# adaLN modulation slabs: output channels on partitions and an accumulating VectorE product instead of partial sums and one-column TensorE products

### What does this kernel compute?

```python
def trunk_layer(x, cvec, ctx, lb, lp):
    ...
    mod = jax.nn.silu(cvec) @ w_mod + b_mod
    sh1, sc1, g1, sh2, sc2, g2 = jnp.split(mod[..., None, :], 6, axis=-1)
    h = rms_norm(x, n1) * (1 + sc1) + sh1
    mix, ctx_out = token_mixer(h, ctx, lb, w_in, a_qn, a_kn, b_qn, b_wq, b_kvn, b_wkv, c_on, w_branch, w_out)
    x = x + g1 * mix
    h = rms_norm(x, n2) * (1 + sc2) + sh2
    x = x + g2 * hier_moe(h, wg, bg, we, be, e_gate, e_up, e_down)
    return x, ctx_out
```

### What does the change do?

The seventeen slabs are laid out with output channels on partitions: 128 channels by 1024 inputs, four such blocks to a slab. The two conditioning vectors, after silu, are written to HBM once as a row, and three times in each layer ScalarE's queue loads that row to all 128 partitions (8 KB each, 1 MB), each time to a place in the shared region that is free just then. One VectorE instruction then multiplies 128 x 1024 weights by the row and sums along the free axis into one column of `mod`; eight of them make a slab, with a wait after each, and one more adds the bias. TensorE's one-column products, their PSUM banks and the separate bias step `gap_done` in the middle of the gates are gone. The places of the gaps stay.

```diff
-        sums_of = {}
...
+        cond_row = early[0:2 * KT, 0, 0:P]
+        cond_dram = nc.dram_tensor("cond_rows", (2 * KT, P), F32).ap()
+        cond_home = (Kl_at, Kl_at, 4 * T)
+
+        def stage_of(name):
+
+            return {"fb0": 0, "fb1": 1}.get(name[:3], 2)
+
+        def cond_all(stage):
+
+            return region[:, cond_home[stage]:cond_home[stage] + 2 * D]
+
+        def cond_scratch(stage):
+
+            return region[:, cond_home[stage] + 2 * D:cond_home[stage] + 3 * D]
+
+        def cond_loaded(l, stage):
+
+            return dma_cond, 16 * (3 * l + stage + 2)
+
+        def mod_ready(l, i):
+
+            return freed_by(("mod", l, i)) if (l, i) < (0, TURNED) else made("mod_summed", ("ready", l, i))
...
TensorE
-            def modulation(l, i):
-
-                key = ("mod", l, i)
-                ps, reader = take(key)
-                if reader:
-                    pe.wait_ge(*reader)
-                pe.wait_ge(*made("mod_summed", (l, i)))
-                for c in range(4):
-                    for g in range(2):
-                        mm = nc.tensor.matmul(ps[:, 2 * c + g:2 * c + g + 1], lhsT=sums_of[l, i][:, g, c * P:(c + 1) * P],
-                                              rhs=con[:, ONES:ONES + 1], start=True, stop=True)
-                mm.then_inc(*fills(key))
...
                     for c in range(2):
                         project(l, f"qc{hh}", c, ("qc", l, hh, c), last=(c == 1))
-                        gap(l, f"fb{hh}{c}")
...
ScalarE
             nc.scalar.activation(cv[:, :], cv[:, :], ACT.Silu).then_inc(*signal("cond", 0))
+            nc.scalar.activation(cond_row, cond_row, ACT.Silu).then_inc(*signal("cond", 1))
+            sc.wait_ge(*made("cond", 1))
+            sc.dma_start(cond_dram, cond_row).then_inc(dma_cond, 16)
+
+            def cond_load(l, stage):
+
+                src = cond_dram.rearrange("a b -> (a b)").unsqueeze(0).broadcast_to([P, 2 * D])
+                sc.wait_ge(*(cond_loaded(l, stage - 1) if l or stage else (dma_cond, 16)))
+                sc.dma_start(cond_all(stage), src).then_inc(dma_cond, 16)
...
+            sc.wait_ge(dma_cond, 16)
             first_copy(0)
...
(after the last attention unit)
+                cond_load(l, 0)
...
+                def recurred(hh):
+
+                    for tag in "fb":
+                        sc.wait_ge(*made(f"kr_{tag}", (l, hh, TT - 1)))
+                        sc.wait_ge(*made("kept", (l, hh, TT - 1, len(LEVELS), tag)))
+                    sc.wait_ge(*full(("U", l, hh, TT - 1)))
+
                 for hh in range(2):
+                    if hh:
+                        recurred(0)
+                        cond_load(l, 1)
...
+                recurred(1)
+                cond_load(l, 2)
                 sc.wait_ge(*made("oc_sum", (l, 1)))
...
VectorE
-            def sum_modulation(l, i):
-
-                n = 4 * P
-                w, sums = W(l, f"m{i}").rearrange("p (k n) -> p k n", k=KT), sums_of[l, i]
-                ve.wait_ge(*loaded(l, f"m{i}"))
-                for k in range(KT):
+            def dot_modulation(l, name, ml, i):
+
+                stage = stage_of(name)
+                w = W(ml, f"m{i}").rearrange("p (c k) -> p c k", c=4)
+                if stage == 1:
+                    for tag in "fb":
+                        ve.wait_ge(*made("kept", (l, 0, TT - 1, len(LEVELS), tag)))
+                ve.wait_ge(*cond_loaded(l, stage))
+                ve.wait_ge(*loaded(ml, f"m{i}"))
+                for c in range(4):
                     for g in range(2):
-                        if k == 0:
-                            ins = V.tensor_scalar(sums[:, g, 0:n], w[:, k, 0:n], cv[:, 2 * k + g:2 * k + g + 1], None, ALU.mult)
-                        else:
-                            ve.wait_ge(*made("mod_partial", (l, i, k - 1, g)))
-                            ins = V.scalar_tensor_tensor(sums[:, g, 0:n], w[:, k, 0:n], cv[:, 2 * k + g:2 * k + g + 1], sums[:, g, 0:n], ALU.mult, ALU.add)
-                        ins.then_inc(*signal("mod_partial", (l, i, k, g)))
-                tally.also("mod_summed", (l, i))
+                        V.scalar_tensor_tensor(cond_scratch(stage), w[:, c, :], 1.0, cond_all(stage)[:, g * D:(g + 1) * D], ALU.mult, ALU.mult,
+                                               accum_out=mod[:, ml, 4 * i + c, g:g + 1]).then_inc(*signal("mod_summed", (ml, i, c, g)))
+                        ve.wait_ge(*made("mod_summed", (ml, i, c, g)))
+                tally.also("mod_summed", (ml, i))
+                m = mod[:, ml, 4 * i:4 * i + 4, :]
+                V.tensor_tensor(m, m, par[:, ml, BM + 4 * i:BM + 4 * i + 4].unsqueeze(2).broadcast_to([P, 4, 2]), ALU.add)\
+                 .then_inc(*signal("mod_summed", ("ready", ml, i)))
...
                     for c in range(4):
                         if c in (0, 2):
                             gap(l, f"fb{hh}{c // 2}")
-                        if c == 3:
-                            gap_done(l, f"fb{hh}0")
-                            gap_done(l, f"fb{hh}1")
                         ve.wait_ge(*freed_by(("fb", l, hh, c)))
...
SyncE
-                             (fing[:, :], A["fing"])):
+                             (fing[:, :], A["fing"]), (cond_row, A["cr"])):
                 sp.dma_start(dst, src).then_inc(dma_con, 16)
...
Layout of a slab
-            s = rows(x["w_mod"][l][:, n * 512:(n + 1) * 512])
+            w = x["w_mod"][l][:, n * 512:(n + 1) * 512]
+            s = rows(w) if (l, n) < (0, TURNED) else w.T.reshape(4, P, D).transpose(1, 0, 2).reshape(P, -1)
```

More of the change, by code:

```diff
@@ L49 @@
 N_BRANCH = 3
-NCDMA = 5
+NCDMA = 6
 NCACHE = 4
@@ L306, in program @@
         Ql = [part([P, 4, P]) for _ in LEVELS]
+        Kl_at = at[0]
         Kl = [None] + [part([P, 4, P]) for _ in LEVELS]
@@ L353, in program @@
         dma_cache = sem("dma_cache")
+        dma_cond = sem("dma_cond")
         dma_state = sem("dma_state")
@@ L382, in program @@
         fill = {(hh, tt): [(hh, j) for j in range(3 * tt, min(3 * tt + 3, KT))] for hh, tt in batches}
[L385 to L389, removed]
-        sums_of = {}
[L391 to L397, removed]
-                else:
-                    i = ("gc", "g2", "g5", "o0", "o1").index(gap)
-                    sums_of[key] = sums_in(region[:, 4 * T + (i % 4) * n_sums:4 * T + (i % 4 + 1) * n_sums])
+        cond_row = early[0:2 * KT, 0, 0:P]
[11 more added lines that the diff above has]
+            return freed_by(("mod", l, i)) if (l, i) < (0, TURNED) else made("mod_summed", ("ready", l, i))
         FILL_STEPS = {3: (0, 1, 2, 3, 5), 2: (0, 2, 4)}
@@ L831, in dve_short @@
                  .then_inc(*signal("ysum" + W_, t))
-            ve.wait_ge(*freed_by(("mod", l, NMOD - 1)))
+            ve.wait_ge(*mod_ready(l, NMOD - 1))
             rows_out(PAIRS - 1)
@@ L1356, in _ @@
                     merge(l, 2, j)
[L1357 to L1360, removed]
                 for j in range(KT):
@@ L1369, in _ @@
                     gemm(("out", l, j), ps[:, 0:T], [(w[:, k, :], tmp[:, k, :]) for k in range(KT)])
-                    if j == 1:
-                        gap(l, "g5")
                     if j % 4 == 3:
                         closes(("out", l, j))
-                        gap(l, f"o{j // 4}")
                 norm(l, 2)
@@ L1478, in _ @@
             nc.scalar.activation(cv[:, :], cv[:, :], ACT.Silu).then_inc(*signal("cond", 0))
+            nc.scalar.activation(cond_row, cond_row, ACT.Silu).then_inc(*signal("cond", 1))
[5 more added lines that the diff above has]
+                sc.dma_start(cond_all(stage), src).then_inc(dma_cond, 16)
             sc.wait_ge(*made("lbmax", 0))
-            nc.scalar.activation(lbw[:, 2:4, :], lbw[:, 0:2, :], ACT.Exp).then_inc(*signal("lbexp", 0))
+            nc.scalar.activation(lbw[:, 2:4, :], lbw[:, 0:2, :], ACT.Exp).then_inc(*signal("cond", 2))
+            sc.wait_ge(dma_cond, 16)
             first_copy(0)
@@ L1733, in std_used @@
                 tally.also("std_used", nrec[0] - 1)
-            def sum_modulation(l, i):
-                n = 4 * P
-                w, sums = W(l, f"m{i}").rearrange("p (k n) -> p k n", k=KT), sums_of[l, i]
-                ve.wait_ge(*loaded(l, f"m{i}"))
-                for k in range(KT):
-                    for g in range(2):
-                        if k == 0:
-                            ins = V.tensor_scalar(sums[:, g, 0:n], w[:, k, 0:n], cv[:, 2 * k + g:2 * k + g + 1], None, ALU.mult)
-                        else:
-                            ve.wait_ge(*made("mod_partial", (l, i, k - 1, g)))
-                            ins = V.scalar_tensor_tensor(sums[:, g, 0:n], w[:, k, 0:n], cv[:, 2 * k + g:2 * k + g + 1], sums[:, g, 0:n], ALU.mult, ALU.add)
-                        ins.then_inc(*signal("mod_partial", (l, i, k, g)))
-                tally.also("mod_summed", (l, i))
+            def dot_modulation(l, name, ml, i):
[7 more added lines that the diff above has]
```

(19 more changed lines are left out.)

### Where does the old version spend its time?

How to read it: one execution, slowest core, us unless ns; L and a number is a source line. 1 busy time by engine, 2 the same in 40 slices (tenths; PEclk the granted TensorE clock), 3 DMA queues, 4 the chain that set the end, 5 groups by cost and what they waited for, 6 DMA issues and landing times.

```text
span 1761.2 us, 25868 instructions
## 1 busy us (share of the span) xinstructions
PE 1645.7 (93%) x10314; PEld 948.0 (54%) x10314; DVE 815.8 (46%) x1820; ACT 443.2 (25%) x1029; POOL 253.5 (14%) x334
## 2 busy tenths in 40 slices
PE   5999999999999979999789999999999997999995
PEld 2655555655555645544356565566555664545443
DVE  2556746767565531101236685567675543011123
ACT  2245423322310031111122661332332003111102
POOL 0010007426300000000001000461560000000000
PEclk9999999999999989999999999999999998999998
DMA  9362042141344629999923400414214661699992
GB/s 394 135 233 109 7 182 82 73 191 49 128 201 155 263 90 408 429 427 427 415 86 123 171 1 31 192 49 155 114 45 197 239 272 63 277 419 428 427 427 94
DMA packets 30655, 361.45 MB, mean 205 GB/s; under 512 B 4312, under 2 KB 5688, under 8 KB 7872
## 3 DMA queue, kind: packets, MB, share of 16 engines
q1 hardware_dynamic: 26560, 341.29, 47.5%
q0 software_dynamic: 3104, 12.13, 2.0%
q10 hardware_dynamic: 864, 6.29, 0.9%
HBM read 352.42 MB, written 15.24 MB: 209 GB/s over the span
## 4 chain that ended last, share of the span: by engine, by line
PE 83%; DMA 8%; DVE 6%; issue 3%; ACT 1%; SPq 0%; DVEq 0%; ACTq 0%
PE bank L980 45%; PE bank L575 10%; DMA sb_slabs<-in_W 8%; PE bank L604 5%; PE bank L546 5%; PE bank L1125 3%; PE bank L1298 2%; PE bank L1244 2%; PE bank L1038 2%; PE bank L1227 1%; PE bank L1064 1%; PE bank L1385 1%; DVE sb_arena L440 1%; PE bank L1333 1%; DVE sb_arena L445 1%
## 5 line engine op out<-in xcount | busy, mean ns | idle before, releaser
L980 PE MATMUL bank<-sb_arena,sb_slabs 128*128 128x384 f32 (+1 forms) x1960 | 668.9, 498 | 5.1 <-ACT sb_arena L1664 5.1
L980 PEld LDWEIGHTS bank<-sb_arena,sb_slabs 128*128 128x128 f32 x1960 | 371.4, 193 | 257.0 <-issue 24.5
L1746 DVE SCALAR_TENSOR_TENSOR sb_arena<-sb_slabs,sb_cv,sb_arena 128x512 f32<-128x512 f32 x238 | 159.1, 744 | 0.0
L2096 POOL DMA_INDIRECT ybuf<-sb_tmp,sb_idx x12 | 11.9, 988 | 734.7 <-ACT sb_arena L696 734.7
L575 PE MATMUL bank<-sb_slabs,sb_arena 128*64 128x512 f32 x512 | 112.4, 594 | 4.7 <-DMA sb_slabs<-in_W 4.7
L575 PE MATMUL bank<-sb_arena 128*64 128x512 f32 x512 | 112.4, 594 | 0.3 <-issue 0.3
L546 PEld LDWEIGHTS bank<-sb_arena 128*128 128x128 f32 x768 | 91.3, 200 | 18.0 <-issue 11.4
L546 PE MATMUL bank<-sb_arena 128*128 128x128 f32 x768 | 94.3, 285 | 6.4 <-DVE sb_arena L748 6.4
L435 POOL TENSOR_TENSOR sb_arena<-sb_arena 64x256 f32<-64x256 f32 x84 | 70.1, 835 | 196.0 <-DVE sb_arena L1924 190.4
L1722 DVE RECIPROCAL sb_arena<-sb_arena 128x384 f32<-128x384 f32 x22 | 56.1, 2550 | 86.1 <-ACT sb_arena L1458 86.1
L1624 ACT ACTIVATE sb_arena<-sb_arena 64x256 f32<-64x256 f32 x168 | 70.7, 421 | 80.7 <-DVE sb_arena L440 70.9
(11 more groups left out here) (231 smaller groups left out, 1840.6 us busy)
## 6 DMA issues: line engine op xcount, KB each, us to landing
sb_slabs<-in_W SPq DMA_DIRECT2D x108, 2048.0 KB, 12.8
sb_arena<-in_W SPq DMA_DIRECT2D x48, 2048.0 KB, 17.4
ybuf<-in_W POOLq DMA_DIRECT2D x6, 1024.0 KB, 9.1
sb_slabs<-in_W SPq DMA_DIRECT2D x6, 1024.0 KB, 8.1
sb_arena<-ybuf ACTq DMA_DIRECT2D x6, 1024.0 KB, 19.0
sb_slabs<-in_W SPq DMA_DIRECT2D x2, 1152.0 KB, 8.8
sb_xT<-in_xT SPq DMA_DIRECT2D x1, 1536.0 KB, 11.5
out_y<-sb_arena SPq DMA_DIRECT2D x2, 768.0 KB, 3.3
```

What stands on the lines that cost most here:

```text
L980: mm = nc.tensor.matmul(out, lhsT=w, rhs=a, start=(i == 0), stop=(i == n - 1))
L1746: ins = V.scalar_tensor_tensor(sums[:, g, 0:n], w[:, k, 0:n], cv[:, 2 * k + g:2 * k + g + 1], sums[:, g, 0:n], ALU.mult, ALU.add)
```

### What were the times without the change?

| What | Value |
|---|---|
| time, median of three runs (lowest, highest) | 1764.87 us (1761.93, 1766.01) |
| the profiled execution's own time, and its span | 1762.96 us, 1761.2 us |
| TensorE matmuls, busy | 1645.7 us, 93% of the span |
| VectorE, busy | 815.8 us, 46% |
| ScalarE, busy | 443.2 us, 25% |
| DMA, mean | 205 GB/s |
| chain that ended last | PE 83%, DMA 8%, DVE 6%, issue 3% |

### Did it help?

New time over old: 0.9877, so faster.

The kernel after takes 1740.8 us, median of four runs (1737.66 to 1742.95), against 1763.4 us before (1757.15 to 1766.01, four runs). The ratio is 0.9877, with a 95% interval from 0.9860 to 0.9894: faster by 21.7 us, give or take 3. The span of the profiled execution is 1739.3 us.

The account below looks back on a forecast made before the run. TensorE was taken to set the pace where the change acts; 15.1 us less about 1 us, plus 10.8 us, made about 25 us of gain, less 3 us allowed, hence 1743 us, range 1736 to 1756.

Parts of the forecast that it names:

- 1.68 us for each of nine slabs in merge and output projections, 15.1 us, less about 1 us: Merge and output projections, both layers: removing TensorE's one-column products gains 15.1 us, less about 1 us beside the residual.
- 2.7 us in each half of the recurrence: Recurrence: projection ends 1.7 us earlier and gates no longer hold the start; 2.7 us per half, 10.8 for four.
- VectorE does about what it did: VectorE's slab sums: sixteen passes of 512 become eight of 1024, 10 to 12 us a slab against 10.2.
- the broadcast row is the tight place of the second half; it lands in some 8 us, and 3 us are allowed for it: Recurrence, second half: row issued at 343.6, landing in some 8 us; VectorE done by 378 to 381; 3 us allowed.
- the expert stage moves along, and behind it nothing changes: Expert stage behind the projections: moves along, since its stream starts when the first pair is read; no separate term given.

### Why was the prediction right, and what in it was not?

The forecast was 1743 us, from 25 us of gain less 3 us of allowance; the kernel takes 1740.8 us instead of 1763.4 us, a ratio of 0.9877 (0.9860 to 0.9894), 21.7 us.

**The main cause: seventeen groups of eight one-column products, 1.68 us each on TensorE, left its chain.** That shortened the two stretches of merge and output projections by 14.2 us and the four halves of the recurrence by 11.2 us. With these products alone put back into the new kernel, of constants and waited for by nobody, the ratio to before rose to 0.9978 (0.9961 to 0.9995), so 17.8 of the 21.7 us were back. With the products taken out of the old kernel, and with them the sum over partitions and the wait of VectorE's gates for it, the ratio fell to 0.9898 (0.9871 to 0.9926), without the new layout, the broadcast row or the accumulating product.

**Step: 1.68 us for each of nine slabs in merge and output projections, 15.1 us, less about 1 us.** Right. The stretch shrank from 112.1 to 105.0 us in layer 0, and in layer 1 by the same once 1.5 us of low clock in the trace of after is set aside (its first 192 records took 63.64 us instead of 62.16): 14.2 us, from eight groups of products. The prediction took off about 1 us for "the last one of each layer", which stands beside the residual; its total of 25 us adds up only if that is 1 us in all. Only layer 0 has such a product; in layer 1 the last one stands amid the output products, and its whole time was gained.

**Step: 2.7 us in each half of the recurrence.** Right, and for the stated reason: the projection ends earlier, and the gates no longer hold the start. At equal clock the four halves became 2.6, 3.0, 2.8 and 2.8 us shorter, 11.2 us together. Two things are in it. With only the bias steps moved away from the gates in the old kernel a half became 1.0 to 1.2 us shorter (ratio of that kernel 0.9963, 0.9949 to 0.9978): the gates had waited for the second product's sums. The rest is the product that had delayed the second q projection.

**Step: VectorE does about what it did.** Right. One pass of 1024 with the accumulating sum takes 1.22 us, and its readout 0.08 us. A slab takes 10.3 us (from 213.76 to 224.07) against 10.2 us.

**Step: the broadcast row is the tight place of the second half; it lands in some 8 us, and 3 us are allowed for it.** The place was right, the term too large. The load took 10.8 us in layer 0 and 9.7 us in layer 1, as slabs were moving, and VectorE still ended its gates 0.8 and 1.9 us ahead of ScalarE's copies: it cost nothing. How little room that was, the run shows in which this load was issued after the first forget gate: the ratio rose to 0.9941 (0.9920 to 0.9962), 11 us, and TensorE's wait ended with VectorE's last gate.

**Step that failed: the expert stage moves along, and behind it nothing changes.** The expert stage did move along: the kernel after was 11.5 us ahead at its first product and 12.5 us ahead at the first product of its last slab. The norm behind it, which the prediction put at nothing, gave some of that back. From the first product of the last slab to layer 1's first projection the kernel before takes 27.8 us and the kernel after 31.7. Of these 3.9 us, 0.7 are the last slab's own products (9.9 us against 9.1, but also 9.9 in the old kernel with its bias steps late, so not the change's); 3.2 are the norm. In its short products TensorE stops after 10 of 64 records for 2.0 us, waiting for nothing that the profile shows, and the next product runs at the low clock (1.99 us instead of 1.10; granted clock 0.60 of full speed over the ten microseconds around it, so mostly the lower of the two levels, 1.2 GHz). With four products of constants (eight records) added earlier, the stop came after 2 records; with 24 it was gone from there (27.3 us), and with the old products put back into the new kernel too (27.7 us). So it belongs to a place in TensorE's instruction stream, and the removal of instructions moved that place into a chain that has no slack. The Trainium skill, "Runtime: NRT & Kernel Launch", Instruction fetch mechanics, says that an engine's instructions are refilled in blocks of 256 while the current one runs, and that crossing a block is "mostly hidden". The moving stop agrees with a block boundary; if it is one, it was not hidden, with 2.0 to 2.6 us.

What the stop waits for is inferred, not shown. In each of the five traces that have such a stop, one 16 KB packet of an instruction queue (q8) is under way in it, and the stop ends 1.3 to 1.5 us after that packet has landed; in the norm of the kernel before, such a packet moves at the same place without a stop. Slab loads start in the same moment (883.58), but they aren't needed for it: with 24 products added, a stop of 1.96 us stood in the kernel's last norm, where only instruction packets moved. No run changed the refill itself.

**The sum.** 11.2 + 14.2 - 3.9 = 21.5 us, against 21.7 measured. The forecast came out so close by luck: the unused allowance of 3 us and the unforeseen 3.9 us cancel. The sum, too, agrees better than it can be known: it sets 3.3 us of low clock aside (4.2 us in the kernel after less 0.95 in the one before), and stretches that no term covers differ between the two profiles both ways: the kernel after is 3.8 us behind when the first half of the recurrence starts, and it gains 4.2 us between layer 0's second half and its merge, of which 2.6 are one long product (5.36 us instead of 7.92). Some 2 us that the two profiles show at the very start (62.0 after against 60.05 at the first gemm behind the q projections) are not the change's: runs of the old kernel without the products, or with late bias steps, whose start is the old one, also stand at 62.0 and 62.1 us.

### What carries over to other kernels?

Price a tiny matmul by what stands before and behind it in the bottleneck engine's chain: eight one-column products with their 128 x 128 weight loads cost 1.68 us of TensorE for almost no arithmetic, and VectorE did the whole sum in the time it had needed for the partial one (10.3 us a slab against 10.2), over the same number of elements. An operand loaded just in time is free only up to the next releaser: compare its consumer's end with what else releases the same wait, here 0.8 us. When instructions are removed, look at short, serial stretches far from the change: a stop without a named cause that moves with the instruction count can take back part of the gain.

### What did the runs show of the hardware?

- A 1 MB load of one 8 KB row to 128 partitions took 10.8 us while weight slabs were moving (355 GB/s in all over those 11 us) and 4.8 us when nothing else moved. Issued 9.4 us later it was used only 3.4 us later, so TensorE's wait grew by 2.6 us in each layer and not by the 8.8 and 7.6 that a load as slow as before would have made of it; with the slower products behind the two waits (3.9 us) that explains 9.1 of the 10.2 us between the two traces, where 16 had been expected. The Trainium skill, "Trainium Kernel Development and Optimization", Key Constraints, says that loads from different engines' queues share the same 16 DMA engines and interleave; this pair of landing times agrees.
- A stop of 2.0 to 2.6 us in TensorE's stream moved by exactly the eight records that were added ahead of it, and ended 1.3 to 1.5 us after a 16 KB packet of an instruction queue had landed. A stop of 1.96 us stood where no data moved on DMA at all.
- After a wait that was 2.6 us longer, the next long product ran mostly at the low clock (granted 0.66 of full speed from 385.7 to 395) and took 8.16 us instead of 5.36 us, more than the wait itself; in other halves, of before as of after, the same product took 5.36 to 7.92 us without a pattern that the change explains.
